# Two norms merged into a mixer's projections, and a matrix memory computed in one stage of ten steps

## The edit

`stage_ends` goes away and its work is done inside `stage_ab_proj`. The context rows use the room of `cv`; the loads of weights follow those of the context rows and of the gain on the same queue. TensorE turns two tiles, and then alternates between a tile's products and the turning of the tile after next. The psum banks of the token products go from six to four, and the turned tiles use the other four.

The two `stage_mlstm` and `stage_ml_out` become `stage_ml`: ten unrolled steps, two without outputs. GpSimd adds the two directions of a pair of tiles as soon as both exist (from the sixth output step on), ScalarE takes their roots, GpSimd scales them one step later; the last pair is added and scaled by VectorE after the steps. The final transposes and products are all at the end. The output gate is loaded after the third step's loads, and GpSimd multiplies it by the head gain in four pieces, one in each of the first four output steps.

```diff
+            # stage_ab_proj, SyncE
+            for t in range(NG):
+                eng.dma_start(CX[:, t, :], A["ctx_2"][0][t * P:(t + 1) * P, :]).then_inc(s_c[t], 16)
+            eng.dma_start(gr[:, :], A["final_norm_g"].partition_broadcast(P)).then_inc(s_g, 16)
             load(0, AV, BANK, 0)
             load(1, BK, 256, 1)
...
+            # TensorE
+            def turn(n):
+                eng.wait_ge(s_xn, n + 1)
+                for i in range(2):
+                    if n >= 2:
+                        eng.wait_ge((s_evv, s_eva)[i], n - 1)
+                    for k in range(KD // 2):
+                        ins = eng.transpose(pair(n, i)[:, k * P:(k + 1) * P], xn[:, n % 3, (i * 4 + k) * P:(i * 4 + k + 1) * P], C.ident[:, :])
+                    ins.then_inc(s_tr, 1)
+            def by_token(t):
+                eng.wait_ge(s_evv, t + 1)
+                eng.wait_ge(s_eva, t + 1)
+                for v in (2 * t, 2 * t + 1):
...
+            turn(0)
+            turn(1)
+            for t in range(NA_):
+                by_token(t)
+                if t + 2 < NA_:
+                    turn(t + 2)
...
+            # ScalarE
+            root1(0)
+            root1(1)
+            for t in range(NG):
+                root2(t)
+            for n in range(NA_):
+                evac(n)
+                if n + 2 < NT:
+                    root1(n + 2)
+                if n + NG < NA_:
+                    root2(n + NG)
+                if n:
+                    token_rows(n - 1)
+            token_rows(NA_ - 1)
...
+            # VectorE
+            eng.wait_ge(s_g, 16)
+            final(0)
+            for n in range(NG):
+                scale(n)
+            final(1)
+            evac(0)
+            scale(NG)
             step(eng.memset(raw[:, :, :], 0.0))
...
             eng.wait_ge(s_par, 16 * npar)
+            for n in range(1, NA_):
+                if n + 1 < NT:
+                    final(n + 1)
+                evac(n)
+                if NG + n < NA_:
+                    scale(NG + n)
+                token_rows(n - 1)
+            token_rows(NA_ - 1)
```

```diff
+            # stage_ml, SyncE: load(m, g) waits for the state update of step m - 2
+            for m in range(NM):
                 for g in g2:
+                    load(m, g)
+                if m == NG:
+                    with nc.allow_non_contiguous_dma(reason="one value per channel"):
+                        eng.dma_start(hg[:, :], head_gain.rearrange("(t p) -> p t", p=P)).then_inc(s_hg, 16)
+                    eng.dma_start(og[:, :, :], S.d["mo"].rearrange("(t p) s -> p t s", p=P)).then_inc(s_og, 16)
+            eng.wait_ge(S.s_mod, 64)
+            first.load(eng)
...
+            # GpSimd
+            for j in range(NT):
+                decayed(j)
+                if j < GH:
+                    gained(j)
+                if j > GH:
+                    for t in PAIRS[j - GH - 1]:
+                        both(t, j)
+                if j > GH + 1:
+                    for i in range(2):
+                        normed(2 * (j - GH - 2) + i)
+            for i in range(4, 6):
+                normed(i)
...
+                # ScalarE, at the end of a step
+                if j > GH:
+                    for i in range(2):
+                        roots(2 * (j - GH - 1) + i, j)
+                    for i in range(2):
+                        root(2 * (j - GH - 1) + i)
...
+                # VectorE, at the end of a step
+                if j > GH:
+                    for i in range(2):
+                        recip(2 * (j - GH - 1) + i)
...
+            # VectorE, after the steps
+            eng.wait_ge(s_both, 6)
+            both(order[6])
+            both(order[7])
+            for i in range(4):
+                final(i)
+            recip(6)
+            recip(7)
+            normed(6)
+            normed(7)
+            for i in range(4, 8):
+                final(i)
```

More of the change, by code:

```diff
@@ L3181, with stage_ab_proj @@
 AT_D = 64
-def stage_ab_proj(nc, C, A, HA, S):
+def stage_ab_proj(nc, C, A, X, HA, S, gains, mod):
     w_in = A["ab_w_in_2"][0]
@@ L3215, in stage_ab_proj @@
         cols = st.sb("cols", [P, 3, GW])
+        gr, junk, xn = st.sb("gr", [P, D]), st.sb("junk", [P, D]), st.sb("xn", [P, 3, D])
+        CX = cv[:, :, 0:D]
+        sq1, rm1, rs1 = (st.sb(x, [P, NT]) for x in ("sq1", "rm1", "rs1"))
+        sq2, rm2, rs2 = (st.sb(x, [P, NA_]) for x in ("sq2", "rm2", "rs2"))
+        s_g, s_q1, s_m1, s_r1, s_x, s_q2, s_m2, s_r2, s_xn, s_tr, s_evv, s_eva = (st.sem(x) for x in (
+            "finalgain", "squares1", "root1", "recip1", "xrows", "squares2", "root2", "recip2", "xn", "xturned", "evac_v", "evac_a"))
+        s_c = [st.sem(f"ctx{t}") for t in range(NG)]
+        where = lambda n: (1, slice(n * P, (n + 1) * P)) if n < NG else (0, slice(n * P, (n + 1) * P))
+        rows = lambda n: CX[:, n, :] if n < NG else X[:, n - NG, :]
+        pair = lambda n, i: C.ps[4 + 2 * (n % 2) + i]
         s_w = [st.sem(f"w{i}") for i in range(6)]
@@ L3370, in rows_exp, with root1, root2, evac @@
                 ins.then_inc(s_gx, 1)
-            for t in range(NA_):
+            def root1(t):
+                eng.activation(junk[:, :], X[:, t, :], ACT.Square, accum_out=sq1[:, t:t + 1]).then_inc(s_q1, 1)
+                eng.wait_ge(s_q1, t + 1)
+                eng.activation(rm1[:, t:t + 1], sq1[:, t:t + 1], ACT.Sqrt, bias=C.eps[:, 0:1], scale=1.0 / D).then_inc(s_m1, 1)
+            def root2(n):
+                if n < NG:
+                    eng.wait_ge(s_c[n], 16)
+                else:
+                    eng.wait_ge(s_x, n - NG + 1)
+                eng.activation(junk[:, :], rows(n), ACT.Square, accum_out=sq2[:, n:n + 1]).then_inc(s_q2, 1)
+                eng.wait_ge(s_q2, n + 1)
+                eng.activation(rm2[:, n:n + 1], sq2[:, n:n + 1], ACT.Sqrt, bias=C.eps[:, 0:1], scale=1.0 / D).then_inc(s_m2, 1)
+            def evac(n):
+                r, ts = where(n)
+                eng.wait_ge(s_tr, 2 * n + 2)
+                for k in range(KD // 2, KD):
+                    ins = eng.activation(HA[:, k, ts], pair(n, 1)[:, (k - 4) * P:(k - 3) * P], ACT.Identity,
+                                         bias=mod[:, 0, k:k + 1, r], scale=gains[:, 0, 0, r, k:k + 1])
+                ins.then_inc(s_eva, 1)
+            def token_rows(t):
                 eng.wait_ge(s_tm, 2 * t + 1)
@@ L3420, in _, with final, scale, evac @@
             step = Steps(eng, s_v)
+            def final(t):
+                eng.wait_ge(s_m1, t + 1)
+                eng.reciprocal(rs1[:, t:t + 1], rm1[:, t:t + 1]).then_inc(s_r1, 1)
+                eng.wait_ge(s_r1, t + 1)
+                eng.scalar_tensor_tensor(X[:, t, :], X[:, t, :], rs1[:, t:t + 1], gr[:, :], ALU.mult, ALU.mult).then_inc(s_x, 1)
+            def scale(n):
+                eng.wait_ge(s_m2, n + 1)
+                eng.reciprocal(rs2[:, n:n + 1], rm2[:, n:n + 1]).then_inc(s_r2, 1)
+                eng.wait_ge(s_r2, n + 1)
+                if n >= 3:
+                    eng.wait_ge(s_tr, 2 * (n - 2))
+                if n >= NG:
+                    eng.wait_ge(s_x, n - NG + 1)
+                eng.tensor_scalar(xn[:, n % 3, :], rows(n), rs2[:, n:n + 1], None, ALU.mult).then_inc(s_xn, 1)
+            def evac(n):
+                r, ts = where(n)
+                eng.wait_ge(s_tr, 2 * n + 1)
+                for k in range(KD // 2):
+                    ins = eng.tensor_scalar(HA[:, k, ts], pair(n, 0)[:, k * P:(k + 1) * P], gains[:, 0, 0, r, k:k + 1],
+                                            mod[:, 0, k:k + 1, r], ALU.mult, ALU.add)
+                ins.then_inc(s_evv, 1)
+            eng.wait_ge(s_g, 16)
[5 more added lines that the diff above has]
+            scale(NG)
             step(eng.memset(raw[:, :, :], 0.0))
@@ L3430, in _, with token_rows @@
             W = RW - 4
-            for t in range(NA_):
+            def token_rows(t):
                 eng.wait_ge(s_tm, 2 * t + 2)
-                ps = C.ps[(2 * t + 1) % 6]
+                ps = C.ps[(2 * t + 1) % 4]
                 for d in range(2):
@@ L3553, with stage_ml @@
 FAR = 1.0e4
-def stage_mlstm(nc, C, S, name, steps, fwd_at, bwd_at, Cst, HX, first, og=None, head_gain=None):
-    GH = ML_H
-    with Stage(nc, name) as st:
+def stage_ml(nc, C, S, Cst, HX, MB, og, head_gain, first):
+    GH, NG = ML_H, CTX // P
+    NM = NG + NT
+    PAIRS = [(3, 4), (2, 5), (1, 6), (0, 7)]
+    with Stage(nc, "ml") as st:
         g2 = range(2)
@@ L3581, in stage_mlstm @@
         cols = [two(f"col{par}", [P, 3, GH]) for par in g2]
+        far = two("far", [P, P])
+        hg = st.sb("hg", [P, GH])
+        ss, rn = (st.sb(x, [P, NT, GH]) for x in ("ss", "rn"))
         s_ld = [sems(f"load{par}") for par in g2]
@@ L3584, in stage_mlstm @@
             "kTps", "qkps", "kw", "dif", "DT", "SD", "qa", "numps", "upps", "h", "state", "rt", "recip"))
[L3585 to L3588, removed]
```

(151 more changed lines are left out.)

218 lines of the change are left out of this document (31 added, 187 removed).

## The computation

```python
x = rms_norm(h, final_norm_g)                      # end of the first block
hx = modulate(x, norm_mix_g[layer], sh1, sc1)      # rmsnorm(x, g) * (1 + scale) + shift
hc = modulate(ctx, norm_mix_g[layer], csh1, csc1)
... = jnp.split(hx @ w_in, AB_OFFSETS, axis=-1)
st_f = mlstm_state_update(zero, kc, vc, fc[0], fc[1])
st_b = mlstm_state_update(zero, rev(kc), rev(vc), rev(bc[0]), rev(bc[1]))
hxf, _ = mlstm_scan(qx, kx, vx, fx[0], fx[1], st_f)
hxb, _ = mlstm_scan(rev(qx), rev(kx), rev(vx), rev(bx[0]), rev(bx[1]), st_b)
a_x = mlstm_output(hxf + rev(hxb), aox, head_g)    # norm per head, * head_g, * sigmoid(o)
```

## Where the time went without the edit

| | before |
|---|---|
| time, median of 3 | 4650.78 us (4643.99 to 4653.27) |
| the profiled execution's time | 4645.05 us |
| its span | 4643.3 us |
| TensorE matmul busy | 4159.4 us, 90% |
| VectorE busy | 1900.6 us, 41% |
| ScalarE busy | 1011.0 us, 22% |
| GpSimd busy | 361.5 us, 8% |
| mean granted TensorE clock | 0.949 |

### One profiled run, no edit

How to read it: one execution, slowest core, us unless ns; L and a number is a source line. 1 busy time by engine, 2 the same in 40 slices (tenths; PEclk the granted TensorE clock), 3 DMA queues, 4 the chain that set the end, 5 groups by cost and what they waited for, 6 DMA issues and landing times. The chain is left out here.

```text
span 4643.3 us, 37101 instructions
## 1 busy us (share of the span) xinstructions
PE 4159.4 (90%) x13298; PEld 2120.7 (46%) x13298; DVE 1900.6 (41%) x3452; ACT 1011.0 (22%) x1952; POOL 361.5 (8%) x349
## 2 busy tenths in 40 slices
PE   8999998988889699785849999998999995999996
PEld 3444444683444454445424444444444542444442
DVE  3556555445757333455761111115656564111111
ACT  3434452343020311272120000003210111000001
POOL 1011010200000000182000000000000000000000
PEclk9999999999999899898879999998999997999998
DMA  5121216447444222007239999952011115999985
GB/s 113 53 64 65 72 57 206 142 118 249 146 149 154 65 69 69 5 1 206 63 133 362 316 314 322 317 193 91 25 50 70 50 39 221 342 315 324 317 310 195
DMA packets 524366, 739.72 MB, mean 159 GB/s; under 512 B 127574, under 2 KB 233910, under 8 KB 524216
## 3 DMA queue, kind: packets, MB, share of 16 engines
q1 hardware_dynamic: 499272, 687.45, 43.9%
q0 software_dynamic: 11744, 43.00, 3.3%
q10 hardware_dynamic: 13200, 7.34, 0.5%
HBM read 660.65 MB, written 77.06 MB: 159 GB/s over the span
## 5 line engine op out<-in xcount | busy, mean ns | idle before, releaser
L2663 PE MATMUL ps<-ffn_w,moe_xT 128*128 128x512 f32 x2048 | 888.6, 594 | 3.3 <-DVE moe_xT L2724 3.3
L2663 PEld LDWEIGHTS ps<-ffn_w,moe_xT 128*128 128x128 f32 x2048 | 390.7, 191 | 495.5 <-issue 491.5
L507 PE MATMUL ps<-hT,pr_w 128*128 128x512 f32 x1344 | 588.6, 595 | 5.1 <-issue 3.8
L2679 PE MATMUL ps<-moe_w,moe_hT 128*128 128x512 f32 x1024 | 444.9, 592 | 0.1
L507 PEld LDWEIGHTS ps<-hT,pr_w 128*128 128x128 f32 x1344 | 254.3, 191 | 319.7 <-issue 316.8
L2737 DVE TENSOR_TENSOR moe_sg<-moe_sg,ps 128x512 f32<-128x512 f32 x64 | 44.0, 688 | 837.7 <-PE ps L2663 837.7
L2679 PEld LDWEIGHTS ps<-moe_w,moe_hT 128*128 128x128 f32 x1024 | 192.1, 190 | 230.1 <-issue 230.1
L2704 ACT ACTIVATE moe_sg<-ps 128x512 f32<-128x512 f32 x64 | 38.2, 597 | 1008.0 <-PE ps L2663 1008.0
L3326 PE MATMUL ps<-hA,abp_w 128*128 128x512 f32 (+1 forms) x624 | 252.3, 565 | 0.6 <-DVE bv L3439 0.6
L2749 DVE SCALAR_TENSOR_TENSOR moe_ye<-ps,moe_gc,moe_gt 128x512 f32<-128x512 f32 x64 | 48.1, 751 | 388.4 <-PE ps L2679 388.4
L3326 PEld LDWEIGHTS ps<-hA,abp_w 128*128 128x128 f32 x624 | 118.2, 190 | 130.6 <-issue 127.8
(11 more groups left out here) (680 smaller groups left out, 5813.9 us busy)
## 6 DMA issues: line engine op xcount, KB each, us to landing
ffn_w<-in_moe_w_gate SPq DMA_DIRECT2D x64, 2048.0 KB, 8.2
ffn_w<-in_moe_w_up SPq DMA_DIRECT2D x64, 2048.0 KB, 8.2
moe_w<-in_moe_w_down SPq DMA_DIRECT2D x64, 2048.0 KB, 10.5
wout_w<-in_w_mod SPq DMA_DIRECT2D x48, 512.0 KB, 3.9
ple_modw<-in_w_mod SPq DMA_DIRECT2D x48, 512.0 KB, 4.7
pr_w<-in_w_in SPq DMA_DIRECT2D x21, 1024.0 KB, 5.7
X<-scratch_grow SPq DMA_DIRECT2D x48, 256.0 KB, 6.3
X<-scratch_k SPq DMA_DIRECT2D x32, 256.0 KB, 5.2
```

The lines of the kernel that those rows point to most:

```text
L507: ins = eng.matmul(C.ps[r % NRING][:, :], w[:, (n // 2) % NW, k, (n % 2) * P:(n % 2 + 1) * P], HT[:, k, half * BANK:(half + 1) * BANK], st ...
L2663: ins = eng.matmul(C.ps[2 + b][:, :], xT[:, k, :], wb[b][:, k, :], start=(k == 0), stop=(k == KD - 1))
L2679: ins = eng.matmul(C.ps[6 + half][:, :], hT[:, k, :], wb[4 + half][:, k, :], start=(k == 0), stop=(k == KD - 1))
```

## Expected

TensorE was taken to stay the limit at the projections; net gains of 22 us there, 17 us between context and sequence steps and 7 us at the memory's end sum to 46 us, all on the chain: 4605 us, between 4590 and 4624.

## Measured

The edit saved 1.0% of the run time.

The changed kernel takes 4602.93 us (4600.29 to 4605.0), the kernel before 4651.94 us in the runs beside it. The ratio is 0.9899, with a 95% interval of 0.9885 to 0.9914.

A forecast was written before the change was run, and what follows sets the result against it.

The forecast's parts named there:

- The projections' term: TensorE's idle stretch before the token products: first product at about 1535 us removes 34 us, transposes between products cost 13; net 22.
- Where the context steps meet the output steps: Matrix memory, last context state update to first sequence step: GpSimd gains, barrier and loads no longer waited for; 17 us go.
- The end of the memory: Last state update to output projection, 20.6 us: six of eight tiles normalised inside the steps, about 11 us stay; net 7.
- ScalarE's change between exponent and root and the extra GpSimd work may cost 3 us: Inside the memory's steps: a cost of 3 us, set against the gain behind the last state update, net 7 us.
- The way to the other side: Ten memory steps of 11.4 us grow by 8 us, projections' transposes stall too: 4665 us; slower had chance 0.03.

## Review

### Why the prediction was right

The forecast was 4605 us, a gain of 46 us; measured were 49 us between the medians and 41.6 us between the profiled spans. The direction, the size and the places were right. That the sum came out so near is in part luck: the gains at the joints were about 12 us larger together than forecast, the cost inside the steps 18 us larger, and the two errors cancel for the most part.

- **The main cause.** The kernel became faster because TensorE stands still for less time at the joints of stages; its busy time stayed at 4159 us. At the projections the stretch from the first block's last product to the first channel product fell by 29.3 us, and with this part of the change alone the kernel took 4622.44 us against 4654.48 us. There, the products running beside the norms are what counts: with all transposes put back ahead of the products, and the weights still fetched early, the stretch was 143.0 us, as long as the 143.4 us before. The wait for weights was saved in that order too, but the norms' chain had become as much longer (36.6 instead of 25.2 us), and nothing ran beside it. What the early weights would give behind a chain of the old length was not measured.
- **The projections' term, forecast 22 us (34 less 13, so rather 21), was 29.3 us.** The first product came 36.3 us sooner (34 forecast), and the transposes between the products cost 0.87 us a tile, 7 us in all. The 13 us of the forecast came from transposes that ran in an otherwise idle TensorE at a granted clock of 0.58; between products it was 1.00. The first product also ran at the higher clock from its start (16 instructions in 7.11 us at a granted clock of 1.00; 8.84 us at 0.80 before). Two tiles' transposes, 3.45 us, came right before it, where there had been 11.9 us without work; but transposes right before it are not enough, for with all of them put ahead of the products it took 8.12 us, at 0.86, right behind the last of them. About 1.4 us went in one wait for a tile.
- **Where the context steps meet the output steps, forecast 17 us, it was 17.4 us** (20.4 to 3.0 us), by what was said: prefetched loads, no barrier, and no wait for GpSimd's gains. The context steps themselves lost another 3.3 us.
- **The end of the memory, from the last state update to the output projection:** the forecast left 11 us of 20.6 there, for one pair's chain and eight products; 9.7 us were left, so 11.0 us went.
- **The step that failed: "ScalarE's change between exponent and root and the extra GpSimd work may cost 3 us".** The eight output steps grew by 20.9 us, from 90.9 to 111.8. With GpSimd's additions, scalings and gains cut to one column per head, and everything else in place, they took 96.2 us and the kernel 4591.82 us instead of 4602.93: GpSimd's work cost 15.6 us. ScalarE's table changes cost nothing that could be seen: with them in place and GpSimd's work cut, step 7, which waits for no load, took 10.2 us, against 10.8 before. The chain, read in step 7 of the trace, is this: VectorE's decay differences stretch from 2.75 to 4.88 us while GpSimd works on SBUF; TensorE, which waits for them, idles 3.9 us and does its next 16 products at a granted clock of 0.50, in 3.6 us (1.9 us at 1.00 before); VectorE waits 2.6 instead of 0.9 us for those, and 0.85 us more for the other direction's. The forecast had looked at whether GpSimd would be late, not at whom it slows while it works.
- **What the forecast didn't name at all:** the gate's load of 2048 KB, moved from the context stage into the output steps, whose own loads keep the DMA engines 73 to 100% busy in all but the last; before, it had landed when the context steps ended, ahead of a gap of 12 us without any load. With that load moved behind all steps and the gains cut, the first two output steps took 25.9 instead of 33.2 us; by the difference to the run with the gains alone cut, the load costs about 4.5 us.
- The way to the other side, steps growing by 8 us each, was half true in kind: the growth was 2.6 us a step on average, 4 to 5 us in the three with GpSimd's whole work. Its 4665 us doesn't follow from its own terms: eight steps by 8 us alone would make 4605 + 64 = 4669 us.

### What to carry to other kernels

At a joint between stages, ask which piece of the next stage needs only a piece of this one: with the weights fetched early, nothing was left over here until the products could run tile by tile beside the norms. Work that is moved into a stretch isn't free because its engine idles there: look at whose operations grow longer while it works, and at whether the granted clock falls behind the new wait. Before a large load is moved, look at how busy the DMA engines are where it lands: here the gap that was removed had had room for it.

### What the hardware showed unexpectedly

- A VectorE operation of 346 ns took up to 1490 ns beside GpSimd, while GpSimd's additions kept their 1.3 us. A single one was as slow in the kernel before (1400 ns) and with GpSimd's extra work cut (1496 ns), where one GpSimd multiplication in a step could meet the differences. What the extra work changed is the sum: eight differences took 4.88 us, against 2.16 us with it cut (both in step 7).
- A delay of about 2 us on VectorE grew to 4 to 5 us a step, as TensorE's next products fell to the lower clock (granted clock 0.78 to 0.88 in these steps, 1.00 before, and 1.00 again in step 7 with GpSimd's work cut). The clock's share, 1.8 us, is read from the trace; no run changed the clock alone.
- Two table loads of ScalarE of 1.28 us each in a step of 10.2 us cost nothing that could be measured.
